# Ten weight transfers of a mixture-of-experts stream, each issued as three pieces

**Profile.** The page is one execution under the profiler, slowest core; times in us unless marked ns, Lnnn a source line. Parts: engine busy times, 40 slices in busy tenths (PEclk is TensorE's granted clock), DMA queues, the critical chain, the costliest instruction groups (busy, mean ns, idle before and its releaser), DMA issues.

```text
span 1650.1 us, 34499 instructions
## 1 busy us (share of the span) xinstructions
PE 1598.5 (97%) x15540; PEld 1070.0 (65%) x15540; DVE 604.8 (37%) x1025; ACT 449.8 (27%) x700; POOL 31.9 (2%) x27
## 2 busy tenths in 40 slices
PE   6999999999999999999999999999999999899996
PEld 5977776799988987776856534565345643356532
DVE  4677776555644677776410110101101011010100
ACT  4554533453534554533300000001100010000110
POOL 0000030000000000030000000000000000000000
PEclk9989999999999999999999999999999999999999
DMA  7433412454654433413998999999999999999995
GB/s 283 162 110 138 153 53 103 155 195 164 251 191 169 158 122 132 151 53 113 427 389 347 392 429 428 424 426 425 428 427 427 424 426 427 428 425 425 426 426 227
DMA packets 41251, 472.74 MB, mean 286 GB/s; under 512 B 4560, under 2 KB 4560, under 8 KB 5648
## 3 DMA queue, kind: packets, MB, share of 16 engines
q1 hardware_dynamic: 40736, 468.86, 70.3%
q0 software_dynamic: 368, 1.65, 0.2%
HBM read 469.44 MB, written 1.05 MB: 285 GB/s over the span
## 4 chain that ended last, share of the span: by engine, by line
PE 85%; DMA 8%; DVE 4%; ACT 2%; issue 1%; SPq 0%; DVEq 0%; ACTq 0%
PE bank L617 72%; DMA pairs_high<-stream 7%; PE bank L1283 1%; PE bank L1352 1%; DVE ring_a_r L1836 1%; DVE arena L1836 1%; PE bank L1047 1%; ACT high_a L1476 1%; PE bank L958 1%; DMA smalls<-small 1%; PE bank L1039 1%; PE bank L697 1%; PE bank L867 0%; PE bank L898 0%; DVE arena L2207 0%
## 5 line engine op out<-in xcount | busy, mean ns | idle before, releaser
L617 PE MATMUL bank<-pairs_high,hsel 128*32 128x256 f32 (+1 forms) x4320 | 334.8, 408 | 2.4 <-DMA pairs_high<-stream 2.4
L617 PEld LDWEIGHTS bank<-pairs_high,hsel 128*32 128x32 f32 (+1 forms) x4320 | 159.0, 113 | 161.9 <-issue 78.8
L1836 DVE TENSOR_TENSOR ring_a_r<-ring_a,high_a 128x2048 fp32r<-128x2048 f32 x82 | 188.0, 2296 | 120.4 <-ACT high_a L1476 120.3
L1836 DVE TENSOR_TENSOR arena<-arena,bank 128x256 f32<-128x256 f32 (+2 forms) x122 | 44.5, 392 | 458.6 <-ACT arena L1748 445.8
L1476 ACT ACTIVATE high_a<-ring_a 128x2048 fp32r<-128x2048 f32 x82 | 157.1, 1916 | 124.7 <-PE bank L617 105.3
L617 PE MATMUL bank<-pairs_high,actT 128*32 128x256 f32 (+1 forms) x2048 | 164.8, 413 | 5.5 <-DMA pairs_high<-stream 5.5
L617 PE MATMUL bank<-hT_h,ring_a_r 128*128 128x256 f32 x592 | 167.4, 283 | 0.0
L617 PE MATMUL bank<-pairs_low,hsel 128*32 128x256 f32 (+1 forms) x1952 | 161.9, 415 | 0.3 <-DMA pairs_low<-stream 0.3
L617 PE MATMUL bank<-high_a,hT_h 128*128 128x512 f32 x384 | 157.1, 409 | 1.0 <-issue 0.8
L1748 ACT ACTIVATE arena<-bank 128x256 f32<-128x256 f32 (+1 forms) x84 | 26.2, 346 | 469.9 <-PE bank L617 469.9
L617 PE MATMUL bank<-high_a,hT_l 128*128 128x512 f32 x384 | 151.1, 394 | 0.0
(11 more groups left out here) (343 smaller groups left out, 1771.0 us busy)
## 6 DMA issues: line engine op xcount, KB each, us to landing
pairs_high<-stream SPq DMA_DIRECT2D x113, 2048.0 KB, 27.4
pairs_low<-stream SPq DMA_DIRECT2D x54, 2048.0 KB, 27.3
ring_a<-stream SPq DMA_DIRECT2D x107, 1024.0 KB, 4.8
pairs_low<-stream SPq DMA_DIRECT2D x2, 1024.0 KB, 35.9
consts<-const SPq DMA_DIRECT2D x1, 1079.0 KB, 7.1
resid<-x SPq DMA_DIRECT2D x1, 1024.0 KB, 4.9
y<-xn SPq DMA_DIRECT2D x2, 512.0 KB, 4.1
smalls<-small SPq DMA_DIRECT2D x1, 824.5 KB, 10.6
```

What stands on the lines that cost most here:

```text
L617: ins = mm(o, lhsT, rhs, start=start, stop=stop)
L1836: return v.tensor_tensor(o, i0, i1, op)
```

**Timings so far.**

| | before |
|---|---|
| time, median of 3 runs | 1655.71 us |
| lowest, highest run | 1652.32, 1656.82 us |
| profiled execution, first to last instruction (the only time recorded of it) | 1650.1 us |
| TensorE busy (matmul), share of the span | 97% |
| VectorE, ScalarE busy | 37%, 27% |
| mean granted TensorE clock | 0.991 |
| bytes moved, mean rate | 472.74 MB, 286 GB/s |
| rate from 1000 to 1600 us | 425 to 427 GB/s |
| 2 MB transfers, issue to landing (median) | 27.4 us |

**Task.**

```python
def moe_swiglu(h, router, w1, w3, w2):          # D_FF_EXPERT = 3584, TOP_K_EXPERTS = 2
    ...
    top_v, top_i = lax.top_k(logits, TOP_K_EXPERTS)
    top_p = jax.nn.softmax(top_v, axis=-1)
    gate = jnp.sum(jax.nn.one_hot(top_i, N_EXPERTS, dtype=jnp.float32) * top_p[..., None], axis=1).astype(h.dtype)
    y = jnp.zeros_like(t)
    for e in range(N_EXPERTS):
        y = y + gate[:, e:e + 1] * swiglu(t, w1[e], w3[e], w2[e])
```

**Change tried.**

`LEANING` holds ten pairs: the first (offset 0) and the eleventh (offset 20) of the experts in places 2 to 6. Each of them is issued as three transfers in place of one: partition rows 0 to 111, then 112 to 119, then 120 to 127, all on the same queue, one behind the other. Each of the three raises the slot's semaphore by 16, so `RING_USES` counts three for such a pair. The bytes, the slots and the order of the stream stay as they were.

```diff
+LEANING = {FIRST_EXPERT + i * EXP_PIECES + j for i in range(2, 7) for j in (0, 20)}
+
+
+def transfers(n):
+    return 3 if n in LEANING else 1
+
+
 RING_USES = []
 for _n in range(PIECES + EXP_PIECES):
     if _n < FIRST_EXPERT:
         RING_USES.append(_n // RING + 1)
     else:
-        RING_USES.append(1 + sum(pair_slot(_m) == pair_slot(_n) for _m in range(FIRST_EXPERT + (_n - FIRST_EXPERT) % 2, _n, 2)))
+        RING_USES.append(transfers(_n - (_n - FIRST_EXPERT) % 2) + sum(transfers(_m) for _m in range(FIRST_EXPERT, _n - 1, 2) if pair_slot(_m) == pair_slot(_n)))
...
                 sp.dma_start(pair(n)[:, 0:PIECE], src[:, 0:PIECE]).then_inc(sem("last_half_in"), 16)
                 sp.dma_start(pair(n)[:, PIECE:2 * PIECE], src[:, PIECE:2 * PIECE]).then_inc(piece_in(n), 16)
+            elif n in LEANING and e is None:
+
+                for rows_ in (slice(0, 112), slice(112, 120), slice(120, 128)):
+                    sp.dma_start(pair(n)[rows_, :], src[rows_, :]).then_inc(piece_in(n), 16)
             else:
                 sp.dma_start(pair(n), src).then_inc(piece_in(n), 16)
```

**Estimate beforehand.** The prediction took the expert stream as the bound: 6.1 us shifted each way would end the late eight at 1627.4 us and the early eight at 1628.1 us, 5.4 us sooner, giving 1650.3 us, range 1645 to 1688 us.

**Effect.** Slower: a run takes 9.1% more time than it did.

| | before | after |
|---|---|---|
| time, median | 1655.87 us (1652.32 to 1656.82, 4 runs) | 1804.32 us (1800.98 to 1810.11, 4 runs) |
| ratio after / before, 95% interval | | 1.0908 (1.0887 to 1.093) |
| span of the profiled execution | 1650.1 us | 1801.9 us (time 1803.78 us) |
| mean granted TensorE clock | 0.991 | 0.963 |
| bytes moved, mean rate | 472.74 MB, 286 GB/s | 472.74 MB, 262 GB/s |

A forecast was written before the change was run, and what follows sets the result against it.

The forecast's parts named there:

- a moved row costs 0.61 us: In the expert stream's changed transfers: a 16 KB row at 26.7 GB/s takes 0.61 us, ten transfers shift 6.1 us each way.
- eight engines that finish 11.5 us ahead of the other eight: In the stream's tail, 1622 to 1633.5 us: share about one half read as eight engines finishing about 11.5 us early.
- 5.4 us of gain: At the stream's end: late eight end at 1627.4 us, early eight at 1628.1 us, so the end comes 5.4 us sooner.
- The rival: Strongest way to slower, in the eight-row pieces: 37 us more on the early eight, about 1687 us; slower overall had 0.39.
- turns at a shared entrance to SBUF: In eight-row pieces: four engines take turns at one SBUF entrance, a row takes 2.46 us instead of 0.61 us.
- The short pieces do run on eight engines: In the eight-row pieces: a partition row moves as one piece, so eight rows occupy at most eight engines.
- Issuing more transfers costs next to nothing: On the sync queue: twenty extra issues cost the idle queue nothing.

**Why the prediction was wrong.**

**The main cause.** The kernel takes 148 us more because the ten changed pairs are written to SBUF in pieces of partition rows that get in each other's way at the partitions they write; around the first of them all sixteen DMA engines slow down to about half rate for 15 us (190 to 216 GB/s in place of 419 to 426), and the stream is what sets the time. That it is the written partitions that matter is shown for pieces of 64 rows: the same 64 rows of the weights, read from the same place in one transfer per changed pair, took the kernel to 1709.95 us when they were written to partitions 0 to 63 and to 1642.39 us when they were written to partitions 32 to 95. The Trainium skill ("SBUF — State Buffer", section "Door 1: The DMA port swizzle") says that partitions 0 to 31 and 32 to 63 share the same eight of 16 ports, so that 0 to 63 reach only eight of them; by that rule 32 to 95 reach all sixteen, and the two runs agree with it (193 and 203 GB/s against 426 and 433 GB/s in the same two windows of 5 us). For the piece of 112 rows, the largest part of the loss, the same cause is argued and not shown. Alone, as one transfer per changed pair, it took the kernel to 1770.68 us, with the same fall of the rate (226 and 236 GB/s); but no run wrote it elsewhere. Why rows 0 to 111 collide, although 32 to 95 lie among them, is open; seven rows per engine, where a full transfer gives eight and one of 64 rows four, may spread them over the partitions in another way.

**Where the 148 us lie.** Added up in the trace, what the 16 KB rows that start after 900 us took above 0.611 us, divided by sixteen engines, is 11.5 us before and 153.5 us after: 142.0 us more per engine. With rows 0 to 111 alone it is 117.1 us (105.6 us more than before; the kernel took 1770.68 us against 1653.68 us), with the two pieces of eight rows alone 43.9 us (32.4 us more; the kernel took 1650.93 us, with 43 us less to move). 105.6 + 32.4 = 138.0 us, nearly the whole. The rest is the tail: the time that an average engine stands idle before the last row of the stream lands grew from 7.1 to 17.6 us. 142.0 + 10.5 = 152.5 us, against 151.8 us between the two profiled spans.

**The step that failed: a moved row costs 0.61 us.** The prediction read the end of the stream as eight engines that finish 11.5 us ahead of the other eight. It took 16 KB at 26.7 GB/s as the price of a row in whatever piece it comes, let the change move ten rows from each late engine to the early ones, and got 5.4 us of gain. In these runs a row cost 0.61 us only where the transfer spanned all partitions, or partitions 32 to 95. In the piece of 112 rows it cost about twice that on every engine, in the pieces of eight about three times, and rows of the ordinary pair behind them were slow as well. The price came from rows that were all of one kind, 128 partitions wide, and nothing in that trace could say what a narrower one costs.

**The rival was right in kind and far too small.** The prediction named turns at a shared entrance to SBUF as its strongest way to slower, for the eight-row pieces alone: four times 0.61 us for a short row, 37 us on the eight engines that carry them, and 1687 us in all. With those pieces alone the extra row time was 32.4 us on the average engine, so the size was near; but that is partly luck: the short rows took about three times 0.61 us and not four, and rows of the ordinary pairs, which the prediction left at full speed, were slow as well, on all sixteen engines and not on eight. Its fault was to leave the piece of 112 rows at full speed, and with it the larger part, 105.6 us; a piece that has 7/8 of the partitions looked harmless. So the upper end of the range, 1688 us, was 116 us short.

**What stood.** The short pieces do run on eight engines: 160 more signals for 20 pieces. Issuing more transfers costs next to nothing: three column pieces per pair, each of all 128 partitions, took 1655.65 us against 1653.68 us. That eight engines finish about 11.5 us ahead of the other eight in the kernel before fits its tail: in the trace eight or nine rows are under way at a time there in place of sixteen. Whether moving ten rows would gain 5 us where it doesn't crowd was not tried. A faster stream could not have given much more: with half of each changed pair left out and the rest written to partitions 32 to 95, TensorE was busy 699.79 of the 700 us from 900 us on, and the kernel took 1642.39 us, 12 us under the kernel before.

**Not the cause.** Uneven load between the engines: two halves of 64 rows, four rows per engine in each, took 1769.26 us. So a loss of this size does not need the odd count of seven rows per engine either, though it may matter within the piece of 112. TensorE's clock: its mean granted value fell from 0.991 to 0.963 where TensorE waits for weights, while the DMA engines stayed busy (share 1.00) at 344 GB/s in place of 422 GB/s from 900 to 1600 us.

**What to carry to other kernels.**

Where a stream sets the time, keep every weight transfer on all 128 partitions and split it by columns rather than by partition rows; a piece's price depends on which partitions it writes, not on its bytes alone. The one narrower set that ran at full rate here was 32 to 95. A DMA share of 1.00 doesn't show that the engines move what they can: read the GB/s beside it, and if they part, look at how long one row takes. When a price is taken from rows that all have one shape, the new shape is a guess, and the range should say so for every new piece, the large one too.

**What was not expected of the hardware.**

- Crowding is not local. With the two eight-row pieces alone, each on eight engines, rows on all sixteen engines were slow (2 to 3 units of 0.611 us), also on those already at the next pair, and they recovered only after about five rows of that full transfer. The Trainium skill ("DMA: Bandwidth & Descriptors", section "Back-pressure in remote DMA") says of another path that a saturated port clogs the way back to engines that share it; the runs here fit that, but none shows where the clog sits.
- It outlasts the piece. Two halves should cost eight rows at twice 0.611 us, 4.9 us per pair or 49 us; 116 us were lost, and the slow rows in the trace add up to 10.4 us per pair.
- The same 64 rows ran at 426 to 433 GB/s into partitions 32 to 95 and at about 200 GB/s (193 and 203) into 0 to 63.
- The engines can drift apart where they crowd: with rows 0 to 111 alone, in which every engine has seven rows, an average engine stood idle for 18.3 us before the last row of the stream, against 7.1 us before. It is not always so: with the 64 rows into partitions 0 to 63 it was 7.8 us.
